# A two-block transformer kernel: PSUM banks handed out in turn instead of by earliest-read step

## The diff under test

Before, `bank` takes the bank whose tenant is read for the last time in the earliest step of the list (`step_of`), and among equals the one given out longest ago. After, the banks are given out in turn, 0 to 7 and round again, whatever their tenants' readers; a set `held` makes the turn pass over banks that stay open for a long time (the sums `nqm` and `nkm`, the first three `conv_in` banks, `x_fin`, the first three `mix_out` banks). The recording of the step number is taken out. No arithmetic, transfer or order of steps is changed.

```diff
@@ bank
             def bank(*label):
 
-                i = min(range(8), key=lambda b: (marks.step_of(*last_out[b]) if last_out[b] else -1, given[b]))
-                turn[0] += 1
-                given[i] = turn[0]
+                i = turn[0]
+                while i in held:
+                    i = (i + 1) % 8
+                turn[0] = (i + 1) % 8
                 if last_out[i]:
                     e.wait_ge(*at(*last_out[i]))
                 last_out[i], bank_of[label] = label, i
@@ mq (the same in mk)
                         if m == 2:
                             mem_sum = bank("var", "nqm")
+                            held.add(bank_of["var", "nqm"])
...
                     columns(mem_sum, 3, tmp(4), one1, False).then_inc(*up("mm", "mq_sum", 3))
+                    held.clear()
@@ ab_open, c
                         open_banks = [bank("conv_in", 0, j) for j in range(3)]
+                        held.update(bank_of["conv_in", 0, j] for j in range(3))
...
-                    if h:
+                    if h == 0:
+                        held.discard(bank_of["conv_in", 0, j])
+                    else:
@@ xs
                     spread("nfin", ("x_fin", 7), ("xs",))
+                    held.add(bank_of["x_fin", 7])
+                elif kind == "xs" and i[0] == 7:
+                    held.clear()
@@ o_open
                         open_banks = [bank("mix_out", n, m) for m in range(3)]
+                        held.update(bank_of["mix_out", n, m] for m in range(3))
+                    elif k == ks[-1]:
+                        held.clear()
@@ Marks
-        self.value[name, *i] = part, self.count[part], self.step
+        self.value[name, *i] = part, self.count[part]
...
-    def step_of(self, name, *i):
-
-        return self.known[name, *i][2] if self.known else 0
```

More of the change, by code:

```diff
@@ L141, in __init__ @@
         self.ctx, self.nc, self.known = ctx, nc, known
-        self.sems, self.count, self.value, self.step = {}, {}, {}, 0
+        self.sems, self.count, self.value = {}, {}, {}
     def sem(self, part):
@@ L158, in at @@
             return self.sem("any"), 1
-        part, count, _ = self.known[name, *i]
+        part, count = self.known[name, *i]
         return self.sem(part), count
-    def step_of(self, name, *i):
-        return self.known[name, *i][2] if self.known else 0
 GROUPS = [[0, 1]] + [list(range(g, g + 4)) for g in range(2, 22, 4)]
@@ L447, in sq @@
             return tmp(s if k == 0 else (a, b)[(k - 1) % 2])
-        bank_of, last_out, given, turn = {}, [None] * 8, [0] * 8, [0]
+        bank_of, last_out, turn, held = {}, [None] * 8, [0], set()
         started = []
@@ L559, in tensor @@
             sel = lambda h: CST[0:4, C_ID + h:C_ID + h + 1].to_broadcast([4, 128])
-            for marks.step, (kind, *i) in enumerate(PLAN):
+            for kind, *i in PLAN:
                 started.append(-(-len(blocks) // PT))
@@ L732, in tensor @@
                             mem_sum = bank("var", "nkm")
+                            held.add(bank_of["var", "nkm"])
                         p = m // 2 - 1
@@ L1809, in scalar @@
             for s, (kind, *i) in enumerate(PLAN):
-                marks.step = s
                 if kind == "f_open" and i[0] == 0:
```

## What the kernel has to compute

```python
def first_block(...):
    x = x + 0.5 * _swiglu(_rms(x, ffn1_norm[l]), ...)
    ...
    merged = g[:, :, 0] * ret_out + g[:, :, 1] * diff_out + g[:, :, 2] * mem_out
    x = x + merged @ w_out[l]
    x = x + 0.5 * _swiglu(_rms(x, ffn2_norm[l]), ...)
    x = _rms(x, final_norm[l])

def mixer_c(hn, pos, w_qkv, b_qkv, sinks, w_o, b_o):
    proj = (hn @ w_qkv + b_qkv).astype(F32)
    q = rope(proj[..., :C_Q]...., pos)
    ...
        sc = jnp.einsum('btkgd,bskd->bkgts', qj, kj) * scale
        sc = jnp.where(valid, sc, -jnp.inf)
        m = jnp.maximum(jnp.max(sc, -1), sink)
        pr = jnp.exp(sc - m[..., None])
        den = jnp.sum(pr, -1) + jnp.exp(sink - m)
        pr = pr / den[..., None]
        return jnp.einsum('bkgts,bskd->btkgd', pr, vj)
    ...
    return o.astype(hn.dtype) @ w_o + b_o

def second_block(...):
    for layer in range(DEPTH_2):
        hn = rmsnorm(h, gains[0])
        mix = mixer_ab(...) if layer % 2 == 0 else mixer_c(...)
        h = h + rmsnorm(mix, gains[1])
        hn = rmsnorm(h, gains[2])
        ff = jnp.square(jax.nn.relu(hn @ w_up[layer])) @ w_down[layer]
        h = h + rmsnorm(ff, gains[3])
        gate = jax.nn.sigmoid(h @ w_ple_gate[layer])
        h = h + gate * (p[layer] @ w_ple[layer])
```

## Where the time went without the edit

| | before |
|---|---|
| median of 3 runs | 3341.97 us (3340.13 to 3347.67) |
| profiled execution | 3347.67 us, span 3345.9 us |
| PE busy | 3215.7 us (96%), 15078 matmuls |
| DVE busy | 1212.0 us (36%) |
| ACT busy | 1230.1 us (37%) |
| POOL busy | 1739.9 us (52%) |
| chain that ended last | PE 84%, DVE 8%, POOL 3%, ACT 2% |
| PE idle in 2600 to 2800 us, in 2800 to 3000 us | 20.84 us, 13.93 us (PE busy 179.16 and 186.07 of 200) |

### One profiled run, no edit

The page is one execution under the profiler, slowest core; times in us unless marked ns, Lnnn a source line. Parts: engine busy times, 40 slices in busy tenths (PEclk is TensorE's granted clock), DMA queues, the critical chain, the costliest instruction groups (busy, mean ns, idle before and its releaser), DMA issues.

```text
span 3345.9 us, 40102 instructions
## 1 busy us (share of the span) xinstructions
PE 3215.7 (96%) x15078; PEld 2621.7 (78%) x15078; DVE 1212.0 (36%) x2152; ACT 1230.1 (37%) x2217; POOL 1739.9 (52%) x1347
## 2 busy tenths in 40 slices
PE   8999999999999999999999898999999898999998
PEld 7888888877777787788888687877888676778886
DVE  3322322214555434232224755524111457331124
ACT  4333333334444435333234322334333335543333
POOL 6555655455444464465556213246555452475564
PEclk9999999999999999999999899999999999899999
DMA  4333322222222233333333102112333221233332
GB/s 155 104 94 99 90 84 79 76 85 74 62 61 66 64 109 95 90 95 101 98 93 97 48 29 61 39 57 85 95 98 95 82 73 35 67 90 97 98 104 73
DMA packets 149839, 275.58 MB, mean 82 GB/s; under 512 B 16528, under 2 KB 17808, under 8 KB 149520
## 3 DMA queue, kind: packets, MB, share of 16 engines
q1 hardware_dynamic: 149648, 273.02, 27.6%
HBM read 270.86 MB, written 2.10 MB: 82 GB/s over the span
## 4 chain that ended last, share of the span: by engine, by line
PE 84%; DVE 8%; POOL 3%; ACT 2%; issue 2%; DMA 1%; SPq 0%; DVEq 0%; ACTq 0%; POOLq 0%
PE PS L481 82%; PE PS L548 2%; POOL WL L2180 1%; DVE AR L1070 1%; POOL SM L2180 1%; DVE TMP L1070 1%; DVE AR L1076 1%; DVE HL L1076 1%; ACT AR L1795 1%; DVE SM L1070 1%; DVE TMP L1076 1%; DVE AL L1070 1%; DVE ACC L1076 1%; POOL TMP L2180 1%; DVE SM L1755 1%
## 5 line engine op out<-in xcount | busy, mean ns | idle before, releaser
L2180 POOL TENSOR_TENSOR WL<-RAW,WH 128x512 fp32r<-128x512 f32 x1002 | 1301.8, 1311 | 1017.4 <-ACT WH L1795 1016.5
L1795 ACT ACTIVATE WH<-RAW 128x512 fp32r<-128x512 f32 x1002 | 618.9, 627 | 1080.2 <-PE PS L481 1019.6
L481 PE MATMUL PS<-HH,WH 128*128 128x512 f32 x2296 | 916.2, 399 | 10.6 <-ACT WH L1795 7.4
L481 PE MATMUL PS<-HL,WH 128*128 128x512 f32 x2296 | 903.6, 394 | 7.3 <-DVE HL L1076 6.3
L481 PE MATMUL PS<-HH,WL 128*128 128x512 f32 x2296 | 902.3, 393 | 2.8 <-POOL WL L2180 2.8
L481 PE MATMUL PS<-AL,WH 128*128 128x512 f32 (+1 forms) x1504 | 583.7, 388 | 10.8 <-DVE AL L1070 10.8
L481 PE MATMUL PS<-AH,WH 128*128 128x512 f32 (+1 forms) x1504 | 586.6, 390 | 7.4 <-ACT AH L1795 7.1
L481 PE MATMUL PS<-AH,WL 128*128 128x512 f32 (+1 forms) x1504 | 582.2, 387 | 0.7 <-POOL WL L2180 0.7
L481 PEld LDWEIGHTS PS<-HH,WH 128*128 128x128 f32 x2296 | 436.2, 190 | 104.6 <-ACT WH L1795 8.1
L481 PEld LDWEIGHTS PS<-HL,WH 128*128 128x128 f32 x2296 | 436.4, 190 | 103.3 <-DVE HL L1076 12.0
L481 PEld LDWEIGHTS PS<-HH,WL 128*128 128x128 f32 x2296 | 435.6, 190 | 97.2 <-POOL WL L2180 5.2
(11 more groups left out here) (208 smaller groups left out, 2576.0 us busy)
## 6 DMA issues: line engine op xcount, KB each, us to landing
RAW<-in_wst SPq DMA_DIRECT2D x1002, 256.0 KB, 2.6
X<-in_x SPq DMA_DIRECT2D x8, 256.0 KB, 5.1
TMP<-in_p SPq DMA_DIRECT2D x8, 256.0 KB, 3.1
out<-X SPq DMA_DIRECT2D x8, 256.0 KB, 2.0
AR<-in_dm SPq DMA_DIRECT2D x1, 1024.0 KB, 7.4
AR<-in_mem SPq DMA_DIRECT2D x1, 1024.0 KB, 5.9
CST<-in_cst SPq DMA_DIRECT2D x1, 964.0 KB, 7.7
AR<-in_pos SPq DMA_DIRECT2D x2, 256.0 KB, 2.9
```

Source lines behind the costliest of these rows:

```text
L481: return e.matmul(o, l, r, start=a, stop=z, skip_group_check=True)
L1795: return e.activation(o, a, f, **kw)
L2180: return e.tensor_tensor(o, a, b, op)
```

## Expected

The prediction took TensorE to bound the kernel and summed its terms as 20 + 4 + 4 + 1 + 1 = 30 us of added time. It forecast 3372 us, with a range of 3354 to 3388 us.

## On the chip

Change in run time: +1.1%.

| | before | after |
|---|---|---|
| median | 3344.15 us (3340.13 to 3347.67, 4 runs) | 3381.32 us (3377.67 to 3382.81, 4 runs) |
| ratio | | 1.011 (95% interval 1.0093 to 1.0128) |
| profiled execution, its span | 3347.67 us, 3345.9 us | 3380.74 us, 3378.9 us |

What follows compares the result with a forecast made beforehand.

Steps and rivals of the forecast that it cites:

- The rotation meets the unread sum in four odd steps: Windowed attention, pairs 2 to 5: `sr` waits for `sc`, 5.6 us later than before; some 5 us each, 20 us.
- The displaced matmuls: Windowed attention's odd steps: `sr`, `ss` and `sp`, 5 us of matmuls, move behind the wait, before transposes and next projection.
- the queue behind the wait: Windowed attention's odd steps: 5 us of matmuls move behind the wait for `sc`, some 5 us lost per step.
- One transpose in the tail: When `mix_out` holds three banks, one `st` meets another unread sum: about 4 us.
- The retention's first values: First four value banks include two unread rotation inputs; TensorE waits past the copy, 3 to 4 us.
- those of windowed attention: Windowed attention's values lose 1.3 us, at two reads of 0.68 us.
- Nothing is lost in the feed-forward stages: Feed-forward stages: a turn of eight banks comes round long after its tenant was read, so nothing was expected.
- 1 us in the recurrent stage: Recurrent stage: unseen waits, 1 us.
- The prediction's own rival: Odd step paced by DVE's softmax, displaced matmuls fit TensorE's idle time, retention's wait made good: about 3345 us; no change 0.08.

## Review

### Why the prediction was right, and where its terms were off

**The main cause of the slowdown is one wait in windowed attention, met four times, and the work queued behind it.** Given in turn, the PSUM bank that the rotation of a projection two pairs ahead receives still holds an older weighted sum, whose last reader on DVE runs late in the same step. TensorE works in program order, so scores and weighted sum wait with the rotation, and then run at a lower clock. With the rotation alone moved to another bank the changed kernel took 3362.6 us instead of 3381.3; with the old rule everywhere and the rotation alone forced onto that bank the kernel took 3362.9 us instead of 3343.2. By the traces the four steps hold 22 us of the 33 us between the two spans: TensorE's idle time in them grew from 7.4 to 19.7 us, and its matmuls there took 9.5 us longer.

The prediction was 3372 us, slower, from 3354 to 3388; the measured 3381.32 us lies inside, and the direction and the main place are as it said. Point by point:

- *The rotation meets the unread sum in four odd steps of the loop, at 5 us each, 20 us.* Place and total hold: 22 us measured. How the total comes about was only half right. The rotation was said to start 5.6 us later in every step; it did so once (5.7 us in the first), and in the other three its start moved by another 3.0 us, because the slower loop took up a wait that had stood in it: in that stretch DVE had waited for POOL four times, 10.9 us in all (5.5 + 5.4), before the change, and after it 2.6 us in the first of the steps and next to nothing in the others.
- *The displaced matmuls were taken at their old durations, 1.10, 1.14 and 2.89 us.* This term was mis-sized. With TensorE idle 4.3 to 6.9 us in each step its granted clock over the stretch fell from 0.98 to 0.81. Rotation and scores, at 2.08 us each against 1.10 and 1.14, ran at the lower of the two clock levels, 1.2 GHz, and the weighted sum in part, at 3.67 us against 2.89. Together they took 2827.14 - 2819.46 = 7.7 us in the second of the four steps; before, they took 2792.07 - 2787.02 = 5.05 us in the first. That is some 2.6 us more in each step. The two errors, too large a shift and too short a block, nearly cancel, and that the total came out at 22 us beside 20 is luck in this part. The Trainium skill says in "TensorE: Matmul & The Clock Gate", section "What's actually happening", that a gate in front of the array passes its full rate or half of it by how busy TensorE has lately been; the rotation's 2.08 us after a wait against 1.10 us agrees.
- *It is the queue behind the wait that costs.* This holds. With the same banks, but the rotation issued behind scores and weighted sum, TensorE still waited 12.0 us for the reader, and the four steps cost 4.9 us instead of 22. The run changed the order and, with it, the clock, so the share of each by itself stays open.
- *One transpose in the tail meets another unread sum, 4 us.* The place was right, the size depends on the rest: 2 us in the changed kernel, where the late rotation had already delayed everything, and 6.7 us once the rotation was repaired (a wait of 10.3 us against 3.6 us for ACT in the kernel before). Passing over that bank too brought 1.0034 of the old time down to 0.9997.
- *The retention's first values wait 3 to 4 us longer, those of windowed attention 1.3 us.* The waits hold: measured as steps in the shift, by which the changed kernel's matmuls start later than the same ones before, 3.7 us (4.4 at the end of it, against 0.7 ahead) and 1.3 us. The cost was larger, 5.8 and 2.8 us, by a term that the prediction did not have: the first matmuls behind each wait ran at the lower clock, those of the retention at 0.63 us instead of 0.39. Passing over the unread banks at both openings brought 6.4 us back.
- *Nothing is lost in the feed-forward stages, and 1 us in the recurrent stage.* In the recurrent stage nothing was lost: the shift is 2.7 us at 1800 and 2.6 us at 2300 us of before. In the feed-forward layers it changes by less than 1 us each, but where the gates that close the second block's two layers open it rises by 1.5 and 2.2 us. There the granted clock was 0.91 against 0.94, and 0.92 against 1.00. In the first mixer it was the other way round, 1.00 against 0.97 between 1030 and 1130 us, where the shift fell by 3.2 of the 3.8 us that it lost there. Why TensorE's clock fell at one of these places in one trace and not in the other stays open.

The prediction's own rival, that the softmax paces the odd step and the displaced matmuls fit into idle time, fails on the loop's own rows: DVE waited 16.7 us for the next projection after the change, against 3.1 us before, so TensorE, not the softmax, ended the step. With the rotation alone on another bank, the four steps took 57.9 us, as in the kernel before; in the changed kernel they took 79.8 us.

The sum of the prediction was 30 us; the traces show 33 and the medians 37. The 33 are made up otherwise than the 30: 21.9 us in the four steps, 5.8 and 2.8 at the two openings and 2.1 at the transposes in the tail, while all the rest comes to 0.5 us. That the larger openings and the smaller tail made up for each other is luck too. The last 4 us have no place in the traces; 3.5 of them are the distance between the profiled execution before, 3347.67 us, and its median, 3344.15 us. The run with all four places repaired (rotation, both openings, transposes in the tail) bounds whatever else the turn costs at 0.07% of the time, 2.3 us, by the upper end of its interval.

The wait itself, a bank not given again before its reader is done, must stay in any version. The Trainium skill asks for it in "PSUM — Partial Sum Buffer", section "PSUM bank collisions raise a hardware error", as a semaphore guard by bank and partition group; every kernel here keeps it, so no run shows what happens without. What may be chosen is which bank is asked for.

### What to carry to other kernels

When buffers are handed out in turn, write down for each tenant how many allocations pass between its writing and its last read; where that is a full turn or more, the next tenant waits. Look then at what stands behind that wait in the same engine's program: here the same wait cost 22 us with the small matmuls queued behind it and 4.9 us with them issued ahead of it. Count also what the queued work loses to the lower clock behind a wait: 9.5 of the 22 us. The rule by last read needed no exceptions here; the turn needed each late reader named, and was as fast only with exceptions at four places beyond those that the change already had.

### What was not expected of the hardware

With waits of 4.3 to 6.9 us in each step of a loop, TensorE's granted clock in it was 0.81 and the rotation took 2.08 us instead of 1.10; with the rotation behind the other matmuls and waits of up to 3.5 us, the clock was 0.97 and the rotation took 1.13 us. The lower clock came behind a shorter wait too: where the values of windowed attention open, TensorE waited 2.4 us after the change, and about 1 us behind that wait matmuls that had taken 0.28 us took 0.41 us for some 3 us.

A wait for several semaphores can also be put down to the wrong engine: the first and longest wait for the old sum's reader, 6.9 us, is listed under ACT, though the reader on DVE ended 0.06 us before the rotation began, much like the 0.05 us in a step that is listed under DVE.
